# The order of VectorE's and ScalarE's work around two attentions

## The chip, the cores and the metric

One core of a Trainium2 chip runs the whole program: TensorE (PE) multiplies, VectorE (DVE), ScalarE (ACT) and GpSimd (POOL) work on vectors, SyncE (SP) issues the loads. The metric is device time of one execution in microseconds, median of several runs; lower is better.

## The reference

Two blocks run one after the other on 256 tokens of width 1024, all in float32. The first has two layers, each `x = x + gate * mixer(adaln_norm(x, c))`:

- layer 0, `nsa_mixer`: one projection gives queries, three pairs of keys and values, an output factor z and gates. Keys and values of one pair are compressed to 15 blocks by a small two-layer network; three attentions (over compressed blocks, selected blocks, a window) are weighted by the gates, multiplied with silu(z) and projected.
- layer 1, `dilated_mixer`: queries and keys are rotated (`rope`), 16 heads attend in three dilation patterns, the three groups are weighted by their log-sums, multiplied with silu(z) and projected.
- `adaln_norm` scales and shifts a normalised x by vectors that come from `silu(c) @ w_ada + b_ada`; they cost a product of one row with 1024 x 3072 weights per layer, and 1024 x 9216 for the second block.

The second block is a gated feed-forward, a hybrid mixer (convolution and gated delta rule) and another feed-forward. The change does not touch it.

## The kernel before, in words

**Products.** Every large product goes through a ring of six buffers in SBUF (`ring`). SP issues the loads in one fixed order of "units" (two chunks of 128 rows x 512 columns, 512 KB); unit u waits until unit u-6 is used up. For a product ScalarE rounds a unit to a high part (L566) and VectorE subtracts to get the low part (L571; for z's outputs GpSimd does it). TensorE then makes three products per chunk and tile of 128 tokens: weights' high part with the left side's high and low parts (L612, L614), and the low part with the left side's high part (L627). A unit has two chunks and two tiles: eight high products, then four low ones, so an output of four units has 48. High and low parts have four slots each.

**Sums.** For the vectors of `adaln_norm` VectorE multiplies weights from the ring by silu(c) and adds them up (L740, L746; "sums", eight steps for each vector n of 512 columns, two steps per unit), TensorE adds over the partitions (`ada_sum`, L777 or L780), and VectorE adds the bias or copies the gate row (`ada_collect`, L822 to L833). The sums' units stand between the product units in the ring's order, and `stream_to(engine, u)` makes an engine do all its work on units up to u in that order; `stream_ahead` goes two units past an output, or none with `more=0`. So the sums of vectors 11 and 12 lie between output 4 and output 5 of the dilated projection: for each engine's program the order is written out by hand, and each engine works strictly in it.

**Turns.** Queries and keys are turned by TensorE (`turn_tokens`, four 128 x 128 transposes a bank of PSUM, L689), in four banks' worth each. Two PSUM banks alternate, so the turn of bank b waits until bank b-2 has been copied out. Even banks are copied by ScalarE, odd ones by VectorE (`read_turns`, L702).

**First attention** (`nsa_dve`, `nsa_act`, `nsa_pe`). After the query projections TensorE turns the plain queries ("qp"), makes the compressed keys and values (L1738, L1743), turns the rotated queries ("qr") and scores all queries against the compressed keys (L1754, 32 small products). VectorE copies keys and values (L1422, L1426), masks the scores (L1440 to L1447), takes sums of the softmax (L1453 to L1457) and scales the results (L1467). Output 4 (half of z) is worked off in between. Three blocks of four sum steps (`some_ada`) are placed by hand: after the qr copies, after the mask, and ahead of L1467. Then the attention over selected blocks and window begins (L1204).

**Dilated attention** (`dil_dve`, `dil_act`, `dil_pe`). Outputs 0 to 3 are queries and keys; VectorE multiplies them with cosines and sines (L1336 to L1339), GpSimd adds (L1355). Outputs 4 and 5 are values, copied by ScalarE (L1877). TensorE turns all of the queries after output 4 and all of the keys after output 5. VectorE's order: low parts and sums up to output 5's second unit, gate row, query banks 1 and 3, everything up to the sums of vector 13, key banks 1 and 3, gate row. The attention (first scores at L1204) waits for all copies and for vector 11's gate row. Outputs 6 and 7 (z) are worked off beside it.

**Behind the dilated attention.** `by_halves` lays the turns of the result and the four partition sums 12 to 15 between the products of `dil_out` 0. VectorE makes the low parts of that output, then collects the four vectors, then (`residual_half_dve`) makes the low parts of output 1's first two units and multiplies output 0 by the gate (L898). `into_norm` runs output 1 by token tile: all four units for tile 0, then for tile 1.

Of the kernel before, what the change touches and what calls it, by code (L numbers as in the profile page):

```python
# [55 lines left out]
CMP_ADA = (4, 4, 4)  # L56
# [342 lines left out]
def build(nc, A, const_ap, out, last_block=2):  # L399
    ctx = ExitStack()  # L400
    with ctx:  # L401
# [114 lines left out]
        plan = Plan(stages)  # L516
# [187 lines left out]
        def read_turns(who, name, dst, banks):  # L704

            for b in banks:
                if turn_reader(name, b) == who:
                    await_turn(ENG[who], name, b)
                    copy(ENG[who], dst(b), turn_bank(name, b)).then_inc(turn_read[who], 1)
# [648 lines left out]
        def nsa_dve(dve, link):  # L1358
# [47 lines left out]
            def some_ada(n):  # L1406
                for _ in range(n):
                    ada_beside(6 + ada_done[0] // 8, ada_done[0] % 8)
                    ada_done[0] += 1
# [6 lines left out]
                    ins = dve.tensor_copy(hid_rep[:, c, g, :, :], src[:, g:g + 1, :].broadcast_to([P, HG, NCMP]))  # L1416
            ins.then_inc(hidden_spread, 1)
            read_turns("dve", "qp", lambda b: qpT[:, 2 * b:2 * b + 2, :].rearrange("p c t -> p (c t)"), range(2, 4))
            dve.wait_ge(cmp_kv_done, 1)
            for odd in range(2):  # L1420
                rows_of = slice(DH * odd, DH * odd + DH)
# [36 lines left out]
            if turn_reader("pc") == "dve":  # L1458
# [1 line left out]
                await_turn(dve, "pc")  # L1460
                dve.tensor_copy(p_cmpT.rearrange("p t g q -> p (t g q)")[0:n, :],
                                turn_bank("pc")[0:n, :]).then_inc(turn_read["dve"], 1)
            some_ada(CMP_ADA[2])
            for i in range(4):
                tt, g = i // 2, i % 2
                dve.wait_ge(cmp_pv_done, i + 1)
# [55 lines left out]
        def nsa_act(act):  # L1522
# [41 lines left out]
            read_turns("act", "qp", lambda b: qpT[:, 2 * b:2 * b + 2, :].rearrange("p c t -> p (c t)"), range(2))  # L1564
            hidden_rows(1)
            read_turns("act", "qp", lambda b: qpT[:, 2 * b:2 * b + 2, :].rearrange("p c t -> p (c t)"), range(2, 4))
            read_turns("act", "qr", lambda b: qrT[:, 2 * b:2 * b + 2, :].rearrange("p c t -> p (c t)"), range(4))
            stream_to("act", plan.outputs["nsa", 4][1][3])
            act.wait_ge(cmp_shifted, 1)
# [235 lines left out]
        def dil_dve(dve, link):  # L1805
            for j in range(4):
                rope_parts(dve, ("dil", j), lambda tt: gemm_bank("dil", j, tt)[:, :], 8)
            stream_ahead("dve", "dil", 4)
            ada_collect_up_to(11)
            read_turns("dve", "dil_q", lambda b: dil_qT[:, 2 * b:2 * b + 2, :].rearrange("p c t -> p (c t)"), range(4))  # L1810
            stream_to("dve", plan.outputs["ada", 13][1][-1])
            read_turns("dve", "dil_k", lambda b: dil_kT[:, 2 * b:2 * b + 2, :].rearrange("p c t -> p (c t)"), range(4))
            ada_collect_up_to(12)

            def weigh(grp):
# [51 lines left out]
            gated(1)  # L1867
            stream_to("dve", out_units[2])
            turned_left_dve(dve, "dil_o", range(2, 4))
            stream_ahead("dve", "dil_out", 0, 0)  # L1870
            ada_collect_up_to(16)

        def dil_act(act):
            for j in (4, 5):
                for tt in range(TT):
                    await_output(act, "dil", j, tt)
                    act.copy(dil_v[:, tt, 8 * (j - 4):8 * (j - 4) + 8, :], gemm_bank("dil", j, tt).rearrange(  # L1877
                        "p (h d) -> p h d", d=DH)).then_inc(bank_free["act", tt], 1)
                if j == 4:
                    read_turns("act", "dil_q", lambda b: dil_qT[:, 2 * b:2 * b + 2, :].rearrange("p c t -> p (c t)"), range(4))  # L1880
                if j == 5:
                    read_turns("act", "dil_k", lambda b: dil_kT[:, 2 * b:2 * b + 2, :].rearrange("p c t -> p (c t)"), range(4))
            dil_att.act(act, lambda p: beside_act(act, "dil", p + 2, p == 4, dil_z))
            act.wait_ge(lse_shifted, 1)
            act.activation(lse_e, lse, ACT.Exp, scale=-1.0).then_inc(lse_exp, 1)
            silu_z(act, "dil", dil_z)
            rounded_halves_act(act, "dil_o", plan.outputs["dil_out", 0][1], "dil", dil_z)
# [6 lines left out]
            rstd_pool(pool, 1)  # L1894

        def dil_pe(pe):
            for j in range(6):
                if j:
                    gemm(pe, "dil", j, from_lhs, "norm1", 512)
                if j in (3, 5):  # L1900
                    ada_sum(pe, 10 if j == 3 else 11)
                if j == 4:
                    pe.wait_ge(rope_done, 12)
                    turn_tokens(pe, "dil_q", lambda tt, c: dil_q[:, tt, 2 * c:2 * c + 2, :].rearrange("p h d -> p (h d)"), range(4))
                if j == 5:
                    pe.wait_ge(rope_done, 16)
                    turn_tokens(pe, "dil_k", lambda tt, c: dil_k[:, tt, 2 * c:2 * c + 2, :].rearrange("p h d -> p (h d)"), range(4))
            await_turns_read(pe, "dil_k", range(4))
            pe.wait_ge(mod_ready, 12)
            await_banks(pe, "dil", 4)  # L1910
            await_banks(pe, "dil", 5)
            products = beside_products(pe, "dil", (6, 7), "norm1", 12)
            dil_att.pe(pe, products, 108 - BEHIND)
            by_halves(pe, "dil_out", "dil_o", 2, lambda tt, c: dil_o[:, tt, 2 * c:2 * c + 2, :].rearrange("p h d -> p (h d)"),
                      products, range(12, 16))
            into_norm(pe, 1, from_lhs, "dil_o")
# [1114 lines left out]
```

## Time and profile before

| what | value |
|---|---|
| median of 3 runs | 1214.35 us (1213.56 to 1215.09) |
| the profiled execution | 1211.64 us, span 1209.8 us |
| mean granted TensorE clock | 0.979 |
| busy: TensorE, VectorE, ScalarE, GpSimd | 1118.7 us (92%), 859.6 (71%), 550.2 (45%), 154.4 (13%) |
| loads of `nsa_w_in` output 4 (four units) issued | 82.45 to 91.63 us |
| a load of `dil_w_in`, issue to landing, median | 4.7 us |

The span runs from the first to the last instruction. A busy share is an average over stages with different limits, so the timelines of single stretches say more. In a timeline row stand start and length in us, the engine, the line of the kernel, the operation, output and inputs, and how many instructions were merged; a bracket gives the idle time before the row and who ended it. Starts and ends of matmuls overlap, as they are pipelined.

### The profile page before, as it was taken

The page shows a single profiled execution, that of the slowest core. Times are in us where ns is not written, and L with a number is a line of the kernel's source. Part 1 is how long each engine was busy: PE and PEld are TensorE (multiplying, and loading weights), DVE is VectorE, ACT ScalarE, POOL GpSimd, SP SyncE. Part 2 cuts the span into 40 slices and gives each one's busy share as a digit, 9 for nine tenths or more (in the row PEclk, how much of TensorE's full clock was granted, in tenths as well). Part 3 has the DMA queues.
Part 4 walks back from the last instruction along what each step waited for, and adds up shares of the span by engine and source line. Part 5 has one row for each costly group of instructions (what it writes and reads, how often), then busy time and mean ns, then how long its engine had stood idle before and what let it go on. Part 6 is the DMA issues. An engine that isn't in the chain of part 4 may idle for free. (4 is left out here: it accounts for less than half of the span.)

```text
span 1209.8 us, 19664 instructions
## 1 busy us (share of the span) xinstructions
PE 1118.7 (92%) x7522; PEld 936.2 (77%) x7522; DVE 859.6 (71%) x1434; ACT 550.2 (45%) x989; POOL 154.4 (13%) x110
## 2 busy tenths in 40 slices
PE   5898899898998899999899999897888998999997
PEld 5676688686786788878688868787878876888886
DVE  5867788699675799955589746748585566955654
ACT  1353674533664534444477744442142435444542
POOL 0010231122312000001000012005041020000020
PEclk9998999999899999999999999889989999999999
DMA  8876346489553699966365544831101245956561
GB/s 321 293 253 209 117 131 226 125 273 296 179 166 107 212 344 344 335 212 194 112 199 178 157 139 135 286 118 38 37 19 56 87 140 164 324 173 209 162 187 69
DMA packets 143531, 221.63 MB, mean 183 GB/s; under 512 B 10865, under 2 KB 66757, under 8 KB 143311
## 3 DMA queue, kind: packets, MB, share of 16 engines
q1 hardware_dynamic: 140532, 216.39, 54.7%
q10 hardware_dynamic: 2907, 4.00, 0.9%
q8 instruction: 60, 0.98, 0.3%
q14 instruction: 32, 0.26, 0.1%
HBM read 219.30 MB, written 1.05 MB: 182 GB/s over the span
## 5 line engine op out<-in xcount | busy, mean ns | idle before, releaser
L566 ACT CAST w_parts<-ring 128x1024 fp32r<-128x1024 f32 (+2 forms) x288 | 290.5, 1036 | 263.5 <-DMA ring<-in_w_ffn_up 67.9
L571 DVE TENSOR_TENSOR w_parts<-ring,w_parts 128x1024 fp32r<-128x1024 f32 (+2 forms) x276 | 341.8, 1275 | 87.5 <-ACT w_parts L566 84.9
L612 PE MATMUL bank<-w_parts,lhs_hi 128*128 128x512 f32 (+2 forms) x960 | 384.7, 401 | 11.0 <-ACT w_parts L566 6.8
L614 PE MATMUL bank<-w_parts,lhs_lo 128*128 128x512 f32 (+2 forms) x960 | 375.5, 391 | 0.0
L627 PE MATMUL bank<-w_parts,lhs_hi 128*128 128x512 f32 (+2 forms) x960 | 264.5, 391 | 19.2 <-DVE w_parts L571 19.2
L627 PEld LDWEIGHTS bank<-w_parts,lhs_hi 128*128 128x128 f32 x960 | 179.0, 189 | 58.9 <-DVE w_parts L571 26.1
L612 PEld LDWEIGHTS bank<-w_parts,lhs_hi 128*128 128x128 f32 x960 | 183.5, 191 | 49.3 <-issue 14.0
L614 PEld LDWEIGHTS bank<-w_parts,lhs_lo 128*128 128x128 f32 x960 | 183.6, 191 | 32.6 <-issue 1.0
L746 DVE SCALAR_TENSOR_TENSOR ada_acc<-ring,c_act,ada_acc 128x512 f32<-128x512 f32 x203 | 164.9, 812 | 15.6 <-DMA ring<-in_ada_w 3.3
L612 PE MATMUL bank<-w_parts,up_hi 128*128 128x512 f32 x176 | 68.7, 390 | 0.0
L614 PE MATMUL bank<-w_parts,up_lo 128*128 128x512 f32 x176 | 68.5, 389 | 0.0
L907 POOL TENSOR_TENSOR x<-x,xn 128x512 f32<-128x512 f32 x10 | 17.6, 1778 | 396.9 <-DVE xn L898 396.9
L689 PE MATMUL bank<-const,arena 128*128 128x128 f32 (+2 forms) x318 | 46.0, 279 | 10.2 <-ACT arena L702 3.2
L689 PEld LDWEIGHTS bank<-const,arena 128*128 128x128 f32 (+2 forms) x318 | 37.6, 143 | 21.4 <-issue 5.8
L627 PE MATMUL bank<-w_parts,up_hi 128*128 128x512 f32 x176 | 48.4, 390 | 0.0
L1946 DVE TENSOR_TENSOR arena<-arena,bank 128x256 f32<-128x256 f32 x44 | 17.6, 418 | 37.9 <-ACT arena L1958 37.6
L2064 DVE SCALAR_TENSOR_TENSOR arena<-arena,cols 128x256 f32<-128x256 f32 x96 | 42.3, 482 | 2.3 <-ACT arena L2054 0.8
L1958 ACT ACTIVATE arena<-bank 128x256 f32<-128x256 f32 x44 | 16.0, 381 | 57.3 <-PE bank L627 56.5
L571 POOL TENSOR_TENSOR w_parts<-ring,w_parts 128x1024 fp32r<-128x1024 f32 x12 | 30.2, 2520 | 72.1 <-ACT w_parts L566 72.1
L2496 PE MATMUL bank<-arena 64*64 64x64 f32 x960 | 33.3, 219 | 6.2 <-issue 6.1
L612 PEld LDWEIGHTS bank<-w_parts,up_hi 128*128 128x128 f32 x176 | 33.0, 188 | 6.8
L614 PEld LDWEIGHTS bank<-w_parts,up_lo 128*128 128x128 f32 x176 | 33.0, 188 | 6.8
(358 smaller groups left out, 1388.7 us busy)
## 6 DMA issues: line engine op xcount, KB each, us to landing
ring<-in_w_ffn_up SPq DMA_DIRECT2D x176, 256.0 KB, 4.1
ring<-in_w_ada SPq DMA_DIRECT2D x72, 512.0 KB, 5.1
ring<-in_ada_w SPq DMA_DIRECT2D x48, 512.0 KB, 4.9
ring<-in_w_ffn_down SPq DMA_DIRECT2D x44, 512.0 KB, 4.6
ring<-in_w_in SPq DMA_DIRECT2D x44, 512.0 KB, 4.5
ring<-in_dil_w_in SPq DMA_DIRECT2D x32, 512.0 KB, 4.7
ring<-in_nsa_w_in SPq DMA_DIRECT2D x20, 512.0 KB, 4.9
ring<-in_w_in SPq DMA_DIRECT2D x20, 416.0 KB, 4.3
```

The costliest lines, as they stand in the source:

```text
L566: eng.copy(hi, raw).then_inc(hi_ready, 1)
L571: eng.tensor_tensor(lo, raw, hi.bitcast(F32), ALU.subtract).then_inc(lo_ready[who], 1)
L612: pe.matmul(b, x_hi, w, start=(k0 + k == 0), stop=False)
L614: mm = pe.matmul(b, x_lo, w, start=False, stop=False)
L627: mm = pe.matmul(bank[2 * plan.pair[o] + tt][:, 0:n], x_hi, lo[:, k * n:(k + 1) * n], start=False, stop=last_k)
L689: mm = pe.transpose(bank_of_turn(i)[0:mout, col:col + kin], src, ident[0:kin, 0:kin])
L746: ins = dve.scalar_tensor_tensor(acc, w, s, acc, ALU.mult, ALU.add)
L907: pool.tensor_tensor(x[:, tt, A_HALF], x[:, tt, A_HALF], y_gated[:, tt, :], ALU.add).then_inc(x_half, 1)
L1946: dve.tensor_tensor(up_h[:, j % 2, tt, :], up_a[:, j % 2, tt, :], gemm_bank(name + "_up", j, tt)[:, 256:512], ALU.mult).then_inc(bank_free ...
L1958: act.activation(up_a[:, j % 2, tt, :], gemm_bank(name + "_up", j, tt)[:, 0:256], ACT.Silu).then_inc(silu_done, 1)
L2064: ins = dve.scalar_tensor_tensor(a, p[:, h, tap:tap + T], tap_weight(b, tap, h), a, ALU.mult, ALU.add)
L2496: mm = pe.matmul(out[half, m * HALF:(m + 1) * HALF], left[half, m, :], right(half, m), start=True, stop=True)
```

## The change

Nothing is added to or taken from the arithmetic; instructions move.

1. First attention: VectorE's low parts of output 4's last two units, and one block of four sum steps (formerly ahead of L1467), stand right behind the plain queries' copies, ahead of the wait for the compressed keys. ScalarE makes the two high parts ahead of the rotated queries' copies.
2. Dilated attention: TensorE turns query banks 0 and 1 between output 4's products, after 24 and 36 of them; query banks 2 and 3 and key banks 0 and 1 between output 5's, after 8, 16, 28 and 40; key bank 2 behind output 5, then the partition sum of vector 11, then key bank 3. VectorE's and ScalarE's copies move to match: VectorE copies query bank 1 behind output 4's low parts and ahead of the sums of vectors 11 and 12, query bank 3 behind the gate row, key bank 1 behind output 5's low parts, key bank 3 behind the sums of vector 13.
3. Behind the dilated attention: the low parts of `dil_out` 1's first two units come ahead of collecting vectors 12 to 15.

```diff
--- before.py
+++ after.py
@@ -1416,6 +1416,8 @@
                     ins = dve.tensor_copy(hid_rep[:, c, g, :, :], src[:, g:g + 1, :].broadcast_to([P, HG, NCMP]))
             ins.then_inc(hidden_spread, 1)
             read_turns("dve", "qp", lambda b: qpT[:, 2 * b:2 * b + 2, :].rearrange("p c t -> p (c t)"), range(2, 4))
+            stream_to("dve", plan.outputs["nsa", 4][1][3])
+            some_ada(CMP_ADA[2])
             dve.wait_ge(cmp_kv_done, 1)
             for odd in range(2):
                 rows_of = slice(DH * odd, DH * odd + DH)
@@ -1460,7 +1462,6 @@
                 await_turn(dve, "pc")
                 dve.tensor_copy(p_cmpT.rearrange("p t g q -> p (t g q)")[0:n, :],
                                 turn_bank("pc")[0:n, :]).then_inc(turn_read["dve"], 1)
-            some_ada(CMP_ADA[2])
             for i in range(4):
                 tt, g = i // 2, i % 2
                 dve.wait_ge(cmp_pv_done, i + 1)
@@ -1564,6 +1565,7 @@
             read_turns("act", "qp", lambda b: qpT[:, 2 * b:2 * b + 2, :].rearrange("p c t -> p (c t)"), range(2))
             hidden_rows(1)
             read_turns("act", "qp", lambda b: qpT[:, 2 * b:2 * b + 2, :].rearrange("p c t -> p (c t)"), range(2, 4))
+            stream_to("act", plan.outputs["nsa", 4][1][3])
             read_turns("act", "qr", lambda b: qrT[:, 2 * b:2 * b + 2, :].rearrange("p c t -> p (c t)"), range(4))
             stream_to("act", plan.outputs["nsa", 4][1][3])
             act.wait_ge(cmp_shifted, 1)
@@ -1805,11 +1807,18 @@
         def dil_dve(dve, link):
             for j in range(4):
                 rope_parts(dve, ("dil", j), lambda tt: gemm_bank("dil", j, tt)[:, :], 8)
+            def turned_rows(name, d, b):
+                read_turns("dve", name, lambda b: d[:, 2 * b:2 * b + 2, :].rearrange("p c t -> p (c t)"), [b])
+
+            stream_to("dve", plan.outputs["dil", 4][1][3])
+            turned_rows("dil_q", dil_qT, 1)
             stream_ahead("dve", "dil", 4)
             ada_collect_up_to(11)
-            read_turns("dve", "dil_q", lambda b: dil_qT[:, 2 * b:2 * b + 2, :].rearrange("p c t -> p (c t)"), range(4))
+            turned_rows("dil_q", dil_qT, 3)
+            stream_to("dve", plan.outputs["dil", 5][1][3])
+            turned_rows("dil_k", dil_kT, 1)
             stream_to("dve", plan.outputs["ada", 13][1][-1])
-            read_turns("dve", "dil_k", lambda b: dil_kT[:, 2 * b:2 * b + 2, :].rearrange("p c t -> p (c t)"), range(4))
+            turned_rows("dil_k", dil_kT, 3)
             ada_collect_up_to(12)
 
             def weigh(grp):
@@ -1867,19 +1876,26 @@
             gated(1)
             stream_to("dve", out_units[2])
             turned_left_dve(dve, "dil_o", range(2, 4))
-            stream_ahead("dve", "dil_out", 0, 0)
+            stream_ahead("dve", "dil_out", 0)
             ada_collect_up_to(16)
 
         def dil_act(act):
+            def turned_rows(name, d, b):
+                read_turns("act", name, lambda b: d[:, 2 * b:2 * b + 2, :].rearrange("p c t -> p (c t)"), [b])
+
+            stream_to("act", plan.outputs["dil", 4][1][3])
+            turned_rows("dil_q", dil_qT, 0)
             for j in (4, 5):
                 for tt in range(TT):
                     await_output(act, "dil", j, tt)
                     act.copy(dil_v[:, tt, 8 * (j - 4):8 * (j - 4) + 8, :], gemm_bank("dil", j, tt).rearrange(
                         "p (h d) -> p h d", d=DH)).then_inc(bank_free["act", tt], 1)
                 if j == 4:
-                    read_turns("act", "dil_q", lambda b: dil_qT[:, 2 * b:2 * b + 2, :].rearrange("p c t -> p (c t)"), range(4))
+                    turned_rows("dil_q", dil_qT, 2)
+                    stream_to("act", plan.outputs["dil", 5][1][3])
+                    turned_rows("dil_k", dil_kT, 0)
                 if j == 5:
-                    read_turns("act", "dil_k", lambda b: dil_kT[:, 2 * b:2 * b + 2, :].rearrange("p c t -> p (c t)"), range(4))
+                    turned_rows("dil_k", dil_kT, 2)
             dil_att.act(act, lambda p: beside_act(act, "dil", p + 2, p == 4, dil_z))
             act.wait_ge(lse_shifted, 1)
             act.activation(lse_e, lse, ACT.Exp, scale=-1.0).then_inc(lse_exp, 1)
@@ -1894,17 +1910,32 @@
             rstd_pool(pool, 1)
 
         def dil_pe(pe):
-            for j in range(6):
-                if j:
-                    gemm(pe, "dil", j, from_lhs, "norm1", 512)
-                if j in (3, 5):
-                    ada_sum(pe, 10 if j == 3 else 11)
-                if j == 4:
-                    pe.wait_ge(rope_done, 12)
-                    turn_tokens(pe, "dil_q", lambda tt, c: dil_q[:, tt, 2 * c:2 * c + 2, :].rearrange("p h d -> p (h d)"), range(4))
-                if j == 5:
+            def dil_rows(d):
+                return lambda tt, c: d[:, tt, 2 * c:2 * c + 2, :].rearrange("p h d -> p (h d)")
+
+            for j in range(1, 4):
+                gemm(pe, "dil", j, from_lhs, "norm1", 512)
+            ada_sum(pe, 10)
+            steps = gemm_steps(pe, "dil", 4, from_lhs, "norm1", 512)
+            pe.wait_ge(rope_done, 12)
+            for b in range(2):
+                for _ in range(24 - 12 * b):
+                    next(steps)
+                turn_tokens(pe, "dil_q", dil_rows(dil_q), [b])
+            for _ in steps:
+                pass
+            steps = gemm_steps(pe, "dil", 5, from_lhs, "norm1", 512)
+            for name, b, n in (("dil_q", 2, 8), ("dil_q", 3, 8), ("dil_k", 0, 12), ("dil_k", 1, 12)):
+                for _ in range(n):
+                    next(steps)
+                if (name, b) == ("dil_k", 0):
                     pe.wait_ge(rope_done, 16)
-                    turn_tokens(pe, "dil_k", lambda tt, c: dil_k[:, tt, 2 * c:2 * c + 2, :].rearrange("p h d -> p (h d)"), range(4))
+                turn_tokens(pe, name, dil_rows(dil_q if name == "dil_q" else dil_k), [b])
+            for _ in steps:
+                pass
+            turn_tokens(pe, "dil_k", dil_rows(dil_k), [2])
+            ada_sum(pe, 11)
+            turn_tokens(pe, "dil_k", dil_rows(dil_k), [3])
             await_turns_read(pe, "dil_k", range(4))
             pe.wait_ge(mod_ready, 12)
             await_banks(pe, "dil", 4)
```

## Rows read from the trace of the kernel before

**Rows 1.** TensorE timeline, dilated turns: start us, us, what [idle before <- who ended it].

```profile
271.11 0.39 PE L614 MATMUL bank<-w_parts,lhs_lo 128*128 128x512 f32 x1
281.80 1.03 PE L689 MATMUL bank<-const,arena 128*128 128x128 f32 x8
...
286.10 0.66 PE L689 MATMUL bank<-const,arena 128*128 128x128 f32 x4 [2.13 <-DVE arena L702]
...
301.84 1.97 PE L689 MATMUL bank<-const,arena 128*128 128x128 f32 x8 [2.44 <-ACT arena L702]
305.37 0.80 PE L1204 MATMUL bank<-arena 64*128 64x128 f32 x4 [1.56 <-DVE arena L702]
```

**Rows 2.** Timeline of VectorE in the same stretch.

```profile
276.57 3.17 DVE L746 SCALAR_TENSOR_TENSOR ada_acc<-ring,c_act,ada_acc 128x512 f32<-128x512 f32 x4
...
282.49 2.36 DVE L571 TENSOR_TENSOR w_parts<-ring,w_parts 128x1024 fp32r<-128x1024 f32 x2
...
286.79 0.69 DVE L702 COPY arena<-bank 128x512 f32<-128x512 f32 x1 [0.75 <-PE bank L689]
...
293.27 7.60 DVE L746 SCALAR_TENSOR_TENSOR ada_acc<-ring,c_act,ada_acc 128x512 f32<-128x512 f32 x7
...
303.85 0.69 DVE L702 COPY arena<-bank 128x512 f32<-128x512 f32 x1 [2.38 <-PE bank L689]
304.45 0.68 DVE L833 TENSOR_SCALAR gate_row<-bank 128x512 f32<-128x512 f32 x1
```

**Rows 3.** Windows, all engines: length, busy us (instructions) per engine, granted clock, DMA.

```profile
298.00:306.00 8.00, 3.99 (x24) 3.09 (x24) 4.72 (x5) 4.37 (x6) 4.21 (x2) 0.74 0.83 272
306.00:346.00 40.00, 40.00 (x261) 31.48 (x260) 30.00 (x95) 24.85 (x80) 14.52 (x6) 0.97 0.58 185
```

**Rows 4.** Timeline of VectorE ahead of the first attention.

```profile
102.72 0.39 DVE L1422 COPY arena<-bank 64x30 f32<-64x30 f32 x2 [3.31 <-PE bank L1743]
...
104.32 0.68 DVE L702 COPY arena<-bank 128x512 f32<-128x512 f32 x1
...
108.63 0.48 DVE L740 TENSOR_SCALAR ada_acc<-ring,c_act 128x512 f32<-128x512 f32 x1
...
111.46 0.71 DVE L1440 TENSOR_TENSOR arena<-bank,const 128x240 f32<-128x240 f32 x2
...
121.20 1.28 DVE L1467 TENSOR_TENSOR arena<-bank,arena 128x512 f32<-128x512 f32 x2
```

**Rows 5.** Timeline of TensorE ahead of the first attention.

```profile
105.55 5.27 PE L1754 MATMUL bank<-arena 128*128 128x30 f32 x32
...
121.94 1.99 PE L1767 MATMUL bank<-arena 120*128 120x512 f32 x4 [2.65 <-DVE arena L1467]
...
125.75 0.49 PE L1204 MATMUL bank<-arena 64*128 64x128 f32 x4 [0.90 <-ACT arena L1595]
```

**Rows 6.** Timeline of VectorE behind the dilated attention.

```profile
369.78 0.23 DVE L822 TENSOR_TENSOR mod_shift<-bank,cols 128x4 f32<-128x4 f32 x2 [7.93 <-PE bank L777]
...
370.86 2.36 DVE L571 TENSOR_TENSOR w_parts<-ring,w_parts 128x1024 fp32r<-128x1024 f32 x2
...
374.33 4.16 DVE L571 TENSOR_TENSOR w_parts<-ring,w_parts 128x1024 fp32r<-128x1024 f32 x2
```

**Rows 7.** Timeline of TensorE behind the dilated attention.

```profile
372.14 0.73 PE L627 MATMUL bank<-w_parts,lhs_hi 128*128 128x512 f32 x2 [1.36 <-DVE w_parts L571]
...
378.55 0.74 PE L627 MATMUL bank<-w_parts,lhs_hi 128*128 128x512 f32 x2 [0.56 <-DVE w_parts L571]
```

**Rows 8.** Timeline of GpSimd beside the sums ahead of the dilated attention.

```profile
297.04 2.49 POOL L571 TENSOR_TENSOR w_parts<-ring,w_parts 128x1024 fp32r<-128x1024 f32 x1 [21.47 <-ACT w_parts L566]
```

**Rows 9.** Timeline of ScalarE ahead of the first attention.

```profile
98.16 0.58 ACT L702 COPY arena<-bank 128x512 f32<-128x512 f32 x1 [0.31 <-PE bank L689]
```

**Rows 10.** Timeline of ScalarE behind the dilated attention.

```profile
359.46 2.95 ACT L566 CAST w_parts<-ring 128x1024 fp32r<-128x1024 f32 x3
```

**Rows 11.** Window ahead of the first attention, columns as in rows 3.

```profile
108.00:110.00 2.00, 2.00 (x12) 2.00 (x11) 1.86 (x3) 0.27 (x1) 0.00 (x0) 0.50 0.50 140
```

## The prediction

> **What bounds the kernel now.** I read the engine shares first: TensorE is busy for 92% of the span, VectorE for 71%, so a reordering can only win where TensorE stands still. Next the timelines of the three places that the change touches, in order of size, one engine at a time, looking at the brackets: how long an engine stood before a row and who released it.
>
> Ahead of the dilated attention TensorE turns queries and keys after outputs 4 and 5 of the projection; it waits 2.13 us for VectorE's copy of a turned bank, 2.44 for ScalarE's, and 1.56 for VectorE's last copy before the first scores at 305.37 [rows 1]. That looks like a prize. But the reader should see who is late: from 276.57, where output 4's low parts are done, to the gate row that ends near 305.1, VectorE has one unbroken queue, with two holes only, 0.75 and 2.38 us [rows 2]. Once attention runs, TensorE is busy 40.00 of 40 us, while from 298 to 306 it was busy 3.99 of 8 at a mean granted clock of 0.74 [rows 3]. So attention takes nothing back: whatever delays its start delays the end.
>
> Ahead of the first attention VectorE stands 3.31 us for the compressed keys and later keeps TensorE waiting 2.65 us [rows 4, 5]. Behind the dilated attention VectorE stands 7.93 us for the sums that TensorE makes in the output product [rows 6]; only then do the next low parts start, and TensorE waits for the fourth of them at 378.55 [rows 7].
>
> **Part 1, dilated queries and keys.** Same instructions, other order. TensorE: output 4's second product is at 271.11 and its turns begin at 281.80, 47 products later, so 0.227 us each and a start at 270.88; four turns are half of the eight in 1.03 us, some 0.44 without the tail [rows 1].
>
> - Bank 1 of the queries is now turned after 36 products and bank 0's turn: 270.88 + 8.19 + 0.88 = 279.95, readable at about 280.15. VectorE has finished output 4's low parts at 276.57 (the next row starts there) and must now wait for that bank: 3.6 us.
> - Behind this waiting copy stand eight sum steps (276.57 to 282.49, 5.92 us) and output 5's first low parts (2.36 us for two) [rows 2]. With the copy at 0.60 the first low part is ready at 280.75 + 5.92 + 1.18 = 287.85. TensorE needs it after output 4 (282.67), eight products and a turn, at 284.93: a new stall of 3.0 us, where before the low parts ran ahead.
> - Eight products more put query bank 3 at 290.21. VectorE, done with its second low part (288.95) and the gate row (0.60), waits 0.9 us.
> - Then 24 products and two key turns: key bank 1 readable at 290.21 + 5.45 + 0.88 + 0.2 = 296.75. VectorE, with its copy and two more low parts, is there at 293.3: 3.4 us.
> - After that it has four steps of vector 12 and all of 13 before it may read key bank 3, and attention waits for that read and for the gate row behind it (the row at 304.45).
>
> Waits added 3.6 + 0.9 + 3.4 = 7.9; holes removed 0.75 + 2.38 = 3.13. VectorE's queue ends **4.7 us later**. Checked forwards: copy done 297.35, sums 3.1 + 8.0, copy and gate row 1.3, so scores at about 310.0 instead of 305.37: 4.6. ScalarE is no later: it must cast output 6's second unit ahead of key bank 2, and that load now waits for a sum step near 302; with 4.7 us for such a load (the table) and the cast it copies that bank near 309.
>
> Two costs have no row of their own. TensorE's new 3.0 us stall may bring the half clock: after the 2.44 us stall eight turns took 1.97 instead of 1.03 us [rows 1], and 0.74 over 8 us means about 4 us at 1.2 GHz [rows 3], which lengthens the two later waits by half of it: between 0 and 2.1, I take 0.6 (the 2.13 us stall brought no drop). And GpSimd's low parts of output 6 (2.49 us, [rows 8]) lie beside the sums: seven steps took 7.60 us in vector 13 where eight took 5.92 before, so one overlap costs about 2.2 [rows 2]. Before, one fell there; now the second may too, as the sums end later: 0 to 1.9, I take 0.5 (the copies at the end don't suffer). Neither goes below zero: a stall makes no clock faster, and the first overlap stays, as output 6's first load is released by a sum step near 298.9, is cast by 304.6 (4.7 and 1.0 later), and vector 13's steps run past 306. Part 1: **+5.8** (4.6 to 8.7).
>
> The Trainium skill (SBUF — State Buffer, section "Who interferes with whom") says that a vector instruction with two SBUF inputs and a GpSimd instruction that reads SBUF share a port, which the first holds for its whole length. The 7.60 us agree. By it a second low part started among the sums would be waited out in full, and the forecast would be about 1.4 higher, 1217.9.
>
> **Part 2, first attention.** ScalarE is free at 98.7 [rows 9] and casts the two units in 2 us (three took 2.95, [rows 10]); VectorE's two low parts then end near 102.0 and four sum steps (2.83, from 108.63 to 111.46) at 104.85. All that fills the hole before 102.72, but overruns it by 2.1: the copies and products for the compressed keys, 1.6 us, end at 106.45 and not 104.32 [rows 4]. Behind them wait the query copy, the last turn and the 32 score products, which start at 107.65, not 105.55 [rows 5]. These took 5.1 us, part of it at a granted clock of 0.50 [rows 11], so scores at about 113.1. VectorE meanwhile does four sums and stands 1.5. From its first mask row to the results were 9.74 us (111.46 to 121.20), now without the third block 6.9: results at 120.0, **1.2 to 1.4 earlier**, and attention's 125.75 with them. Were the score products at full clock, VectorE's own queue would set 118.5: -2.7. Were the 12 products behind them at half, about -0.5, and if the query turns slipped too, +0.3. I take -1.3. The loads of these units, needed 6 us earlier now, are issued by 91.6 (the table), 7 us ahead of the cast.
>
> **Part 3, dilated output.** The two low parts (2.28 us from 370.86 to the next row at 373.14) move into the 7.93 us hole; ScalarE has cast those units by 362.4 [rows 6, 10]. All behind the sums moves up by 2.28: the residual's first half, GpSimd's additions, and the pair that needs 4.16 us beside them, whose second one ends TensorE's last wait of the first token tile [rows 6, 7]. The norm chain hangs on that tile. **-2.3**; between -2.8, were the last wait (0.56) to go as well, and -1.4, were only TensorE's first stall (1.36 ahead of 372.14) to go. If the hole were gone the pair would cost its 2.28 again.
>
> **Sum.** 5.8 - 1.3 - 2.3 = +2.2 us. The profiled execution took 1211.64 (span 1209.8 and 1.8 around it), 2.7 below the median; I add to the median: 1214.35 + 2.2 = **1216.5**.
>
> **Rivals.**
>
> *A, both extra costs come whole.* Part 1 at 8.7: 1214.35 + 8.7 - 3.6 = 1219.5. For it: a 2.44 us stall was followed by half clock. Against: one of 2.13 was not.
>
> *B, the other side: TensorE and not VectorE is late at the queries.* If VectorE reached query bank 1 only when it is turned (from 280.15 on, 3.6 us later than in this profile), no wait would be added, both holes would close, and part 1 would give -3.1: 1214.35 - 3.1 - 1.3 - 2.3 = 1207.6. Between 276.57 and 280.15 it goes in proportion; from about 278.5 on the kernel is no slower. For it: TensorE's 6 us of waits in the same stretch. Against: VectorE's row at 276.57 has nothing left to do before that copy.
>
> *C, small terms all kind.* Score products at full clock and part 1 at its bare 4.6: 4.6 - 2.7 - 2.3 = -0.4, 1213.9. For it: the clock falls only in the course of those products; against: TensorE stands longer ahead of them now.
>
> **How the numbers follow.** Forecast 0.45, A 0.22, B in part or whole 0.18, C 0.15. A measurement of this kernel can tell about 0.2%, 2.4 us. The forecast's own spread (1215 to 1218) lies astride that edge: 0.25 slower, 0.20 same. A is slower; C same but for 0.02; B faster. So slower 0.47, same 0.33, faster 0.20. Range 1211.5 to 1220.5 leaves out B's better half and A's tail; the forecast's own is 1215 to 1218.
>
> **What would show it.** VectorE waiting some 3.5 us for a query turn right after output 4's low parts, and again for a key turn; TensorE waiting 3 us for a low part in output 5; first scores of the dilated attention 5 to 6 us later against their output 4; no wait on the key turns. In part 2 the compressed-key rows later but the results earlier; in part 3 the 7.93 us hole smaller by the two low parts. Wrong if VectorE doesn't wait at query bank 1, or if attention starts before its sums end.

## The result and the profile after

The changed kernel takes 1219.12 us (median of 5 runs, 1218.14 to 1221.04) against 1214.35 for the kernel before (5 runs beside it, 1213.56 to 1215.51): a ratio of 1.0045 with a 95% interval of 1.0023 to 1.0066, some 2.8 to 8.0 us slower. That lies in the range on record (1211.5 to 1220.5) and 2.6 us above the predicted 1216.5, nearest to rival A's 1219.5. The profiled execution took 1218.32 us with a span of 1216.5. The page's first part (engine, busy us, share of the span, instructions) shows the same work as before:

```profile
span 1216.5 us, 19663 instructions
PE 1117.9 (92%) x7522; PEld 936.5 (77%) x7522; DVE 861.0 (71%) x1434; ACT 550.5 (45%) x989; POOL 154.5 (13%) x110
```

So what was lost was lost in waits. Ahead of the dilated attention, VectorE (columns as in the rows of before; the brackets are what to read) now stands three times at a turn, where [rows 2] had two short holes:

```profile
280.10 0.69 DVE L702 COPY arena<-bank 128x512 f32<-128x512 f32 x1 [3.52 <-PE bank L689]
...
286.63 2.36 DVE L571 TENSOR_TENSOR w_parts<-ring,w_parts 128x1024 fp32r<-128x1024 f32 x2
...
292.06 0.69 DVE L702 COPY arena<-bank 128x512 f32<-128x512 f32 x1 [2.48 <-PE bank L689]
...
298.48 0.69 DVE L702 COPY arena<-bank 128x512 f32<-128x512 f32 x1 [3.46 <-PE bank L689]
...
302.70 9.59 DVE L746 SCALAR_TENSOR_TENSOR ada_acc<-ring,c_act,ada_acc 128x512 f32<-128x512 f32 x7
312.22 0.68 DVE L702 COPY arena<-bank 128x512 f32<-128x512 f32 x1
312.82 0.68 DVE L833 TENSOR_SCALAR gate_row<-bank 128x512 f32<-128x512 f32 x1
```

TensorE in the same stretch (against [rows 1]) waits for the first low part behind those sums, then for the end of VectorE's queue:

```profile
287.90 1.84 PE L627 MATMUL bank<-w_parts,lhs_hi 128*128 128x512 f32 x4 [2.80 <-DVE w_parts L571]
...
291.25 0.78 PE L689 MATMUL bank<-const,arena 128*128 128x128 f32 x4
...
313.70 0.80 PE L1204 MATMUL bank<-arena 64*128 64x128 f32 x4 [11.66 <-DVE gate_row L833]
```

Before, TensorE stood 1.56 us at that last place, for a copy [rows 1]. Two more things stretch the queue. In GpSimd's timeline the first two low parts of output 6 now lie beside vector 13's seven steps; before, only the one of [rows 8] lay wholly there:

```profile
305.31 2.83 POOL L571 TENSOR_TENSOR w_parts<-ring,w_parts 128x1024 fp32r<-128x1024 f32 x1 [29.81 <-ACT w_parts L566]
309.03 2.71 POOL L571 TENSOR_TENSOR w_parts<-ring,w_parts 128x1024 fp32r<-128x1024 f32 x1 [0.89 <-ACT w_parts L566]
```

And the windows (columns as in [rows 3]) show a granted clock of 0.72 in the 6 us around TensorE's new stall. The same four low products take 1.08 us elsewhere in this output and 1.84 here. In the last two windows TensorE has 0.30 us of work in 8, and then attention fills 40.00 of 40, as before: nothing is given back.

```profile
286.00:292.00 6.00, 4.10 (x13) 3.25 (x14) 3.58 (x4) 1.98 (x2) 0.00 (x0) 0.72 0.98 345
306.00:314.00 8.00, 0.30 (x2) 0.33 (x4) 7.35 (x5) 3.79 (x5) 4.85 (x2) 0.50 0.62 199
314.00:354.00 40.00, 40.00 (x253) 31.36 (x252) 29.07 (x94) 24.50 (x79) 14.51 (x6) 0.94 0.64 209
```

Ahead of the first attention VectorE (against [rows 4]) now works through the hole and reaches the compressed keys late, but makes the results (L1468, which was L1467) without a third block of sums in between:

```profile
101.33 2.36 DVE L571 TENSOR_TENSOR w_parts<-ring,w_parts 128x1024 fp32r<-128x1024 f32 x2 [0.33 <-ACT w_parts L566]
...
106.43 0.38 DVE L1424 COPY arena<-bank 64x30 f32<-64x30 f32 x2
...
114.86 0.72 DVE L1442 TENSOR_TENSOR arena<-bank,const 128x240 f32<-128x240 f32 x2 [1.24 <-PE bank L1756]
...
121.52 1.29 DVE L1468 TENSOR_TENSOR arena<-bank,arena 128x512 f32<-128x512 f32 x2
```

TensorE (against [rows 5]) pays 2.76 us for the late copy ahead of the score products and is spared the 2.65 us ahead of its last products (L1769, which was L1767):

```profile
108.77 0.66 PE L689 MATMUL bank<-const,arena 128*128 128x128 f32 x4 [2.76 <-DVE arena L702]
109.27 5.56 PE L1756 MATMUL bank<-arena 128*128 128x30 f32 x32
...
122.83 1.88 PE L1769 MATMUL bank<-arena 120*128 120x512 f32 x4
...
126.54 0.49 PE L1204 MATMUL bank<-arena 64*128 64x128 f32 x4 [0.91 <-ACT arena L1597]
```

Behind the dilated attention (VectorE, against [rows 6]) the hole has shrunk by the two low parts, 7.93 to 5.66, and L822 is followed at once by the gate:

```profile
378.93 0.23 DVE L822 TENSOR_TENSOR mod_shift<-bank,cols 128x4 f32<-128x4 f32 x2 [5.66 <-PE bank L777]
...
381.24 4.17 DVE L571 TENSOR_TENSOR w_parts<-ring,w_parts 128x1024 fp32r<-128x1024 f32 x2
386.23 0.69 DVE L924 TENSOR_TENSOR xn<-bank,gate_row 128x512 f32<-128x512 f32 x1 [0.82 <-PE bank L627]
```

**Stages.** Totals of single executions scatter by some microseconds (last section), so I cut each profile at rows that every version has and compare stages. Starts, from the timelines: *in*, VectorE's first rotation step (L1336) of the query projections' output 1; *att1*, first L1204; *sum10*, TensorE's sum of vector 10 (L780) ahead of dilated output 4; *att2*, first L1204 of the dilated attention; *sum12*, first L777 behind it; *x0*, L924 of token tile 0. All in us.

| kernel | in to att1 | att1 to sum10 | sum10 to att2 | att2 to sum12 | sum12 to x0 | x0 to end |
|---|---|---|---|---|---|---|
| before | 32.96 | 144.27 | 35.35 | 55.20 | 18.75 | 830.48 |
| after | 32.15 | 143.38 | 43.78 | 56.01 | 16.52 | 830.27 |
| e1 part 1 alone | 34.63 | 144.17 | 43.74 | 55.97 | 18.77 | 830.73 |
| e2 part 2 alone | 33.77 | 143.40 | 35.20 | 55.45 | 18.75 | 824.31 |
| e3 part 3 alone | 34.39 | 144.37 | 35.24 | 53.61 | 16.51 | 830.88 |
| e12 parts 2 and 3 | 33.80 | 143.40 | 35.83 | 56.56 | 16.52 | 831.04 |
| e5 | 34.39 | 144.30 | 37.41 | 56.11 | 18.75 | 831.68 |
| e4 | 34.56 | 144.39 | 33.38 | 56.16 | 18.75 | 834.73 |
| e6 | 32.97 | 144.35 | 41.50 | 55.54 | 18.75 | 831.23 |
| e7 | 31.27 | 143.38 | 35.52 | 55.14 | 18.75 | 829.99 |
| e13 | 31.23 | 143.37 | 35.63 | 56.54 | 16.52 | 830.02 |
| e10 | 35.48 | 141.80 | 29.13 | 57.30 | 18.76 | 824.87 |
| e11 | 31.24 | 143.44 | 29.13 | 53.71 | 16.51 | 823.93 |

The third column repeats to 0.7 us and the fifth to 0.1 among kernels that are alike there. The fourth doesn't: 53.6 to 56.6 in kernels whose dilated attention is untouched. The granted clock accounts for it. In windows of half a microsecond from the first scores on it is 0.50 for some 3.3 us before, 5.2 after and 6.3 in e12, and 1.00 throughout in e3 and e11; each of these stages is 53.6 to 53.7 plus a little under half of that time. Before, e3 and e12 have the same order ahead of that attention, so after's 0.8 us is not counted as a price of the change. With the first two columns summed, the old order gave 177.2 to 179.0 and part 2's 175.5 to 177.2.

### The profile page after: what moved, and what is told of

Read it like the earlier page. It is cut to its first block and busy times, and to the rows that moved or that the text cites. A ratio compares the mean times of both kernels' runs of the same rounds, so it can differ in the third digit from the quotient of the medians.

```text
span 1216.5 us, 19663 instructions
## 1 busy us (share of the span) xinstructions
PE 1117.9 (92%) x7522; PEld 936.5 (77%) x7522; DVE 861.0 (71%) x1434; ACT 550.5 (45%) x989; POOL 154.5 (13%) x110
## 5 line engine op out<-in xcount | busy, mean ns | idle before, releaser
L746 DVE SCALAR_TENSOR_TENSOR ada_acc<-ring,c_act,ada_acc 128x512 f32<-128x512 f32 x203 | 165.9, 817 | 14.6 <-DMA ring<-in_ada_w 3.7
```

The lines of the kernel that those rows point to most:

```text
L746: ins = dve.scalar_tensor_tensor(acc, w, s, acc, ALU.mult, ALU.add)
```

## The experiments

My theory: VectorE's strict queue sets the start of the dilated attention; each of its new waits, and whatever lengthens the sums behind them, comes whole to the end; parts 2 and 3 give back what was priced. Rivals: the turns among the products cost TensorE time of their own; the gains are lost again further on.

**e1, part 1 alone.** The changed kernel with parts 2 and 3 undone:

```diff
             read_turns("dve", "qp", ...)
-            stream_to("dve", plan.outputs["nsa", 4][1][3])
-            some_ada(CMP_ADA[2])
...
+            some_ada(CMP_ADA[2])
             for i in range(4):
...
-            stream_ahead("dve", "dil_out", 0)
+            stream_ahead("dve", "dil_out", 0, 0)
```

> Part 1 alone (queries and keys turned among products, with VectorE's and ScalarE's copies moved; the other two parts undone). Theory: part 1 carries all of the loss, through VectorE's waits for query bank 1 (3.5 us), query bank 3 (2.5) and key bank 1 (3.5), less the two holes it closes (3.1), and a second overlap of GpSimd's low parts with the sums (2): +8 to +9 us over the kernel before, some 1223. Rival: the loss is spread over the parts, and parts 2 and 3 cost too: then part 1 alone gives at most the whole +4.8.

Measured: 1223.6 us, ratio 1.0101 (1.0070 to 1.0132). The stage is 43.74 us, after's 43.78 and 8.4 above before's. By the stages part 1 alone is all of the loss, and neither other part makes it better or worse.

**e2, part 2 alone.** The kernel before with

```diff
             read_turns("dve", "qp", ..., range(2, 4))
+            stream_to("dve", plan.outputs["nsa", 4][1][3])
+            some_ada(CMP_ADA[2])
...
-            some_ada(CMP_ADA[2])
             for i in range(4):
...
             read_turns("act", "qp", ..., range(2, 4))
+            stream_to("act", plan.outputs["nsa", 4][1][3])
```

> Part 2 alone (first attention: two low parts and one block of four sum steps ahead of the wait for the compressed keys). Theory: the hole of 3.3 us is filled, the scores come 2 us later, the results 0.8 to 1.3 earlier; -0.8 to -1.7 us. Rival: what the changed kernel's profile shows here is only a different start of that execution (its rows begin 1.6 us later): 0.

Measured: 1216.0, ratio 1.0008 (0.9984 to 1.0033). The total tells nothing of 2 us. The stages do: *att1 to sum10* is 143.4 in every kernel with the early low parts and 144.2 to 144.4 in the others (but for e10, 141.8, the one profile without a half-clock stretch between 227 and 237), and *in to att1* is 33.77 against 32.96 to 35.48.

**e3, part 3 alone.**

```diff
-            stream_ahead("dve", "dil_out", 0, 0)
+            stream_ahead("dve", "dil_out", 0)
```

> Part 3 alone (two low parts of dil_out 1 ahead of collecting the four vectors). Theory: -2.3 us, the whole pair of low parts leaves the path to token tile 0; VectorE's wait for the sums falls from 7.9 to 5.7. Rival: the norm or the feed-forward behind it gives it back by waiting for its loads: 0.

Measured: 1213.42, ratio 1.0000 (0.9975 to 1.0025): again no total to be read. The stage is 16.51 against 18.75, so 2.24 us, in every kernel that has this line. This profile also bears on part 1. In it TensorE fell to half clock at a wait for query bank 3's turn (granted clock 0.50 from 288 to 294):

```profile
288.18 1.12 PE L689 MATMUL bank<-const,arena 128*128 128x128 f32 x4 [1.97 <-DVE arena L702]
```

It reached the sum of vector 11 at 30.4 us behind that of vector 10, not 27.5 as before, and the first scores still came at 35.24 (before 35.35): TensorE had some 3 us to spare there.

**e12, parts 2 and 3 together,** both diffs above on the kernel before.

> Parts 2 and 3 together, part 1 left as it was before. My theory, that the three parts add up and that part 1 alone carries the loss: stages as in the single runs, first attention 0.7 to 0.8 us earlier, the stretch from it to vector 10's sum about 0.9 shorter, the one ahead of the products of dil_out (sum of vector 12 to the residual's first tile) 16.5 instead of 18.75, sum -3.9 us, 1210.5 against 1214.4. Rival, that gains of two or three microseconds at these places are given back in the second block: within 1 us of before.

Measured: 1212.33, ratio 0.9988 (0.9970 to 1.0007), -3.6 to +0.8 us. The stages came as foreseen (33.80, 143.40, 16.52); in this execution attention took 56.56. The interval leaves the theory and the rival open: inconclusive as a total, right by stages.

**e5, one wait undone.** Part 1 alone, VectorE copying query bank 1 behind the sums:

```diff
-            stream_to("dve", plan.outputs["dil", 4][1][3])
-            turned_rows("dil_q", dil_qT, 1)
             stream_ahead("dve", "dil", 4)
+            turned_rows("dil_q", dil_qT, 1)
             ada_collect_up_to(11)
```

> Part 1 as it is, but VectorE reads query bank 1 behind output 5's first low parts instead of ahead of the sums: one of the two long waits is taken away, that for key bank 1 is left. Measured by the stretch from the sum of vector 10 to the first scores (35.2 to 35.4 us before, 43.7 to 43.8 with part 1). Theory (VectorE's waits add up): the wait of 3.5 and TensorE's stall with its half clock go, a wait of 1.4 for query bank 3 and one of 3.4 for key bank 1 stay: 37 to 39 us. Rival (one long wait alone does the damage, at query bank 1): back to 35.4 or less.

Measured (one run, 1218.53): stage 37.41, so 6.3 of the 8.4 us hang on this one copy. VectorE's timeline:

```profile
290.27 0.69 DVE L702 COPY arena<-bank 128x512 f32<-128x512 f32 x1 [1.45 <-PE bank L689]
...
296.70 0.69 DVE L702 COPY arena<-bank 128x512 f32<-128x512 f32 x1 [3.47 <-PE bank L689]
...
300.91 7.84 DVE L746 SCALAR_TENSOR_TENSOR ada_acc<-ring,c_act,ada_acc 128x512 f32<-128x512 f32 x7
```

With the copy went its own wait (3.52 us in e1), TensorE's stall with its half clock (the wait at query bank 3 fell from 2.47 to 1.45) and the second overlap with GpSimd (7.84 us for seven steps, not 9.60): 3.5, 1.0 and 1.8, together the 6.3.

**e4, both long waits undone.** As e5, and key bank 1 copied after vector 13's first unit:

```diff
-            stream_to("dve", plan.outputs["dil", 5][1][3])
+            stream_to("dve", plan.outputs["ada", 13][1][0])
             turned_rows("dil_k", dil_kT, 1)
```

> Part 1's order of TensorE and ScalarE, but VectorE reads query bank 1 only after output 5's first low parts, and key bank 1 after the first two sum steps of vector 13: it never arrives ahead of a turn. Theory (VectorE's queue is the path, and only its waits cost): both holes of before close, none is added: -3 us, about 1211, first scores of the dilated attention some 3 us earlier than before. Rival (turns among products cost TensorE itself, by changing between kinds of product eight times): slower than before, by +3 or more.

Measured: 1213.28, ratio 1.0001 (0.9981 to 1.0021), stage 33.38. The stage gained 1.97 on before, not 3: a miss of 1 us. VectorE still stood 1.47 us at query bank 3, which I had not counted:

```profile
289.49 0.69 DVE L702 COPY arena<-bank 128x512 f32<-128x512 f32 x1 [1.47 <-PE bank L689]
```

TensorE's timeline shows that the turns were not late: all was turned by 299.5, and TensorE then stood for VectorE.

```profile
286.91 1.18 PE L627 MATMUL bank<-w_parts,lhs_hi 128*128 128x512 f32 x4
...
288.86 0.60 PE L689 MATMUL bank<-const,arena 128*128 128x128 f32 x4
...
292.07 0.60 PE L689 MATMUL bank<-const,arena 128*128 128x128 f32 x4
...
298.88 0.60 PE L689 MATMUL bank<-const,arena 128*128 128x128 f32 x4
305.36 0.80 PE L1204 MATMUL bank<-arena 64*128 64x128 f32 x4 [5.88 <-DVE gate_row L833]
```

Against the first rival: the turns at 288.86 and 292.07 in this timeline lie 3.21 us apart with 12 products between, of 0.2275 us each (2.73), so a turn in the stream costs 0.48, against the half of 1.03 it had in [rows 1].

**e6, GpSimd held back.** Part 1 alone, the low parts on GpSimd released by the gate row:

```diff
             rope_add(pool, ("dil", j), ...)
+            pool.wait_ge(mod_ready, 12)
             stream_ahead("pool", "dil", 7, 0)
```

> Part 1 as it is, but GpSimd begins output 6's low parts only after the gate row of vector 11, so that they no longer lie beside the sums of vector 13. Theory (the two overlaps cost the sums about 4 us): the seven steps of vector 13 fall from 9.6 to 5.4 us, the stretch from the sum of vector 10 to the first scores from 43.7 to 39.5 to 40; attention may give a part back where it waits for those low parts. Rival (the steps wait for their weights, not for GpSimd): no change, 43.7.

Measured (one run, 1220.65): stage 41.50. VectorE, the price of the overlaps:

```profile
304.54 5.68 DVE L746 SCALAR_TENSOR_TENSOR ada_acc<-ring,c_act,ada_acc 128x512 f32<-128x512 f32 x7
...
310.74 0.68 DVE L833 TENSOR_SCALAR gate_row<-bank 128x512 f32<-128x512 f32 x1
```

Seven steps take 5.68 us alone, 7.60 to 7.84 with one low part of GpSimd beside them, 9.59 with two: 1.75 to 2.2 each. The Trainium skill (SBUF — State Buffer, "Who interferes with whom") has the two engines share a port that one holds for a whole instruction; the trace agrees, at somewhat less than GpSimd's own 2.3 to 2.8 us each. The stage fell by 2.2 and not by the 3.7 to 4.2 expected, as a wait that VectorE's queue had hidden took over. ScalarE's timeline names it:

```profile
310.68 1.04 ACT L566 CAST w_parts<-ring 128x1024 fp32r<-128x1024 f32 x1 [3.73 <-DMA ring<-in_dil_w_in]
311.63 1.06 ACT L1889 COPY arena<-bank 128x512 f32<-128x512 f32 x2
312.59 0.60 ACT L702 COPY arena<-bank 128x512 f32<-128x512 f32 x1
```

The cast of output 6's second unit waits for its load, and key bank 2's copy stands behind it, 40.8 us behind vector 10's sum, as it had stood 40.1 behind it in e1; scores at 313.28 instead of 0.9 after the gate row, 311.6, which would have been a stage of 39.8.

**e7, part 2's low parts without its sums.** Part 2 alone, the third block of sums joined to the first:

```diff
             stream_to("dve", plan.outputs["nsa", 4][1][3])
-            some_ada(CMP_ADA[2])
...
             some_ada(CMP_ADA[0])
+            some_ada(CMP_ADA[2])
             dve.wait_ge(cmp_scored, 1)
```

> Part 2 in another form: only the two low parts go ahead of the wait for the compressed keys, the third block of sum steps joins the first, behind the query copies. Measured from the first rotation row of output 1 to the first scores of the first attention (34.4 to 34.6 us in executions with the old order on this chip, 33.8 with part 2). Theory (part 2 overruns its hole by 2 us and delays the scores; the low parts alone fit it): scores as early as before, results 2 us earlier: 32.4 to 32.8. Rival (the order of the blocks makes no difference, as VectorE's sum of work is the same): 33.8.

Measured (one run, 1208.64): *in to att1* 31.27, better than expected by over 1 us. VectorE now waits 0.61 us for the compressed keys and is in time for the query copy:

```profile
102.67 0.39 DVE L1423 COPY arena<-bank 64x30 f32<-64x30 f32 x2 [0.61 <-PE bank L1745]
...
106.83 4.04 DVE L746 SCALAR_TENSOR_TENSOR ada_acc<-ring,c_act,ada_acc 128x512 f32<-128x512 f32 x5
```

So part 2's overrun, foreseen as 2.1 us, is what kept its gain small: the four sums belong under the score products, not ahead of the keys.

**e13, the same with part 3.**

> Parts 2 and 3, but with part 2's four sum steps joined to the first block of four, behind the copies of the compressed keys and rotated queries, instead of ahead of them; part 1 left out. My theory, that part 2's low parts belong in VectorE's wait and its sums do not: from output 1's rotation to the first attention 31.3 to 31.5 us (33.0 before, 32.2 to 33.8 with the sums ahead), the next stage 143.4 as with part 2, dil_out 16.5; sum about -4.8 to -5.5, 1209. Rival, that the first attention then waits for something else and only part 2's order of sums changes: 32.2 or more, no better than parts 2 and 3 as they stand.

Measured: 1209.4, ratio 0.9959 (0.9939 to 0.9979); stages 31.23, 143.37, 16.52. As the theory had it.

**e10, part 1 repaired.** e4, with VectorE's copies later, vector 13's last sums behind the gate row, and ScalarE's casts behind key bank 2:

```diff
             ada_collect_up_to(11)
+            stream_to("dve", plan.outputs["dil", 5][1][2])
             turned_rows("dil_q", dil_qT, 3)
...
-            stream_to("dve", plan.outputs["ada", 13][1][-1])
+            stream_to("dve", plan.outputs["ada", 13][1][2])
             turned_rows("dil_k", dil_kT, 3)
             ada_collect_up_to(12)
+            stream_to("dve", plan.outputs["ada", 13][1][-1])
...
-                    await_output(act, "dil", j, tt)
+                    (await_output if j == 4 else await_tile)(act, "dil", j, tt)
...
                     turned_rows("dil_k", dil_kT, 2)
+            stream_to("act", BESIDE_UNITS["dil"][1])
```

> Part 1 alone, repaired: the turns stand among the products as in the change, but VectorE copies query bank 1 behind the sums of vectors 11 and 12's first half, query bank 3 behind output 5's third low part, key bank 1 after the first unit of vector 13 and key bank 3 after its third, with vector 13's last steps beside attention, and ScalarE's cast no longer ahead of key bank 2. My theory, that the loss of part 1 is VectorE's queue and not the turns' places: from vector 10's sum to the first scores about 29 us (35.3 before, 43.8 in the change), total about 6 below before, 1208. Rival, that turns among products cost TensorE time of their own or that the attention gives the gain back: stage above 33, or total within 2 us of before.

Measured: 1208.71, ratio 0.9956 (0.9929 to 0.9984), stage 29.13: with the same places of the turns as in the change, 14.6 us less than in it (some of that because vector 13's last two steps now lie in attention). The rival that the turns' places cost falls. Part of the gain was lost again in attention (57.30): VectorE's first two moved sums met GpSimd's low parts there and held up the masks, for which TensorE waited 2.02 us, and some 3.4 us at half clock followed. The order alone doesn't cost this: in e11, which shares it, the same two sums took 2.76 us, TensorE didn't wait, and the stage is 53.71. The sums in e10, TensorE's wait in e10, the sums in e11:

```profile
298.88 4.78 DVE L746 SCALAR_TENSOR_TENSOR ada_acc<-ring,c_act,ada_acc 128x512 f32<-128x512 f32 x2
```

```profile
304.83 0.49 PE L1204 MATMUL bank<-arena 64*128 64x128 f32 x4 [2.02 <-DVE arena L1254]
```

```profile
296.26 2.76 DVE L746 SCALAR_TENSOR_TENSOR ada_acc<-ring,c_act,ada_acc 128x512 f32<-128x512 f32 x2
```

**e11, all three, repaired:** e10, e7's order and part 3.

> A version made from the findings: turns among products as in part 1, but VectorE never arrives ahead of a turn (query bank 1 behind output 5's first low parts, query bank 3 behind its third, key bank 1 behind two steps of vector 13, key bank 3 and the gate row ahead of the last two steps), ScalarE copies key bank 2 ahead of output 6's high parts; part 2 in the form with the joined block; part 3 as it is. Theory (VectorE's queue is the path): the stretch to the first scores of the dilated attention 30 to 31 us (35.3 before), -2 in the first attention, -2.2 behind: -8 us in all, about 1206. Rival (interleaving costs TensorE): the stretch at 33.4 or more, -5 at best.

Measured: 1202.39 (1192.53 to 1206.49), ratio 0.9914 (0.9893 to 0.9935), 8 to 13 us below before: it beats both kernels. Stages 31.24, 29.13, 16.51. In its TensorE timeline first scores wait 1.63 us for the last copy, as they did 1.56 in [rows 1]:

```profile
296.55 0.49 PE L1204 MATMUL bank<-arena 64*128 64x128 f32 x4 [1.63 <-DVE arena L702]
```

## Why the prediction came out as it did

**The chain of part 1 was right.** VectorE's waits were 3.52, 2.48 and 3.46 us for a predicted 3.6, 0.9 and 3.4; the copy of query bank 1 ended at 280.71 (280.75), TensorE's new stall was 2.80 (3.0), key bank 2 was copied at 309.82 (near 309), and both of [rows 2]'s holes closed. Rival B, TensorE late at the queries, fell with the first of these; e10 shows that its gain was to be had, but only with VectorE's copies placed later.

**The step that failed is the pricing of the two extras,** "I take 0.6" and "I take 0.5". The stage lengthened by 8.43 (43.78 less 35.35), against 4.65 bare and 5.8 in all. Key bank 1's copy began at 298.48, 1.7 after the predicted 296.75; from its end to the scores were 14.61 us (299.09 to 313.70) where the prediction had 12.65 (297.35 to 310.0), 2.0 more. The first is the half clock: the eight products between the stall and query bank 3's turn took 3.35 us (287.90 to 291.25), and 1.95 in e4, where no stall stood ahead (286.91 to 288.86), which is most of the 1.6 that the second wait grew by. The second is the second GpSimd overlap (9.59 against 7.60). Both came almost whole, as rival A had it (8.7): by its mechanism the outcome is A, held at 0.22, and not the forecast. e5 shows that both hung on one copy: with it the stall, the half clock and the second overlap went together. I had priced them as two small chances. How the second overlap hangs on the copy was not tried by itself: GpSimd's second low part began 6.3 us behind the start of the seven steps, against 7.1 before and 7.2 in e5, and its own load follows a sum step. The ground for the low price of the half clock, that the 2.13 us stall brought no drop, was weak: in e3 one of 1.97 us at the same turn was followed by one. The length of a stall doesn't decide it alone.

**Part 2** gave 0.8 ahead of attention (predicted 1.3): the score products took 5.56 us instead of 5.1 and began at 109.27, 14.88 behind *in*, as foreseen (107.65 on before's scale, 14.86). A further 0.9 came behind the start of attention, which I had not seen. In the windows of attention's beginning, first before, then after, TensorE is back at full clock:

```profile
126.00:134.00 8.00, 6.74 (x46) 4.90 (x45) 6.50 (x28) 5.23 (x21) 2.35 (x1) 0.79 0.05 5
```

```profile
126.00:134.00 8.00, 5.71 (x46) 4.26 (x47) 6.54 (x28) 6.24 (x24) 2.35 (x1) 1.00 0.05 7
```

The 2.65 us that TensorE stood ahead of its last products [rows 5] are gone, and the low clock that followed them with it. That the one caused the other was not tried by itself; in every profile with that wait (2.65 to 3.17 us) (before, e1, e3 to e6, e10) a half-clock stretch begins between 121 and 131, and in those without it (after, e2, e7, e11 to e13) there is none from 119 to 227.

**Part 3** gave 2.24 for 2.3, with TensorE's waits as named.

**The sum.** By stages 8.4 - 0.8 - 0.9 - 2.2 = +4.5, the measured +4.8. The 2.3 us between the forecast's +2.2 and this are the two extras (2.6 too small), part 2's share at attention (0.5 too large) and its share behind (0.9 not foreseen). That last share is luck: without it the sum would have been 3.2 off.

## What to carry to other kernels

Before moving a copy forward in an engine that is itself late, compare the moment when the engine would reach it with the moment when its input is there: a wait in a strict queue is paid by everything behind it, and here one copy cost 6.3 us (e5) and a second another 4.0 (e4). Price what can follow such a wait together and not as separate small chances: here the starved engine's lower clock and the new overlap both went with one copy (e5). And put work into a hole only as much as fits: of part 2's steps the low parts fitted, the four sums overran, and moving these under other work was worth another 0.9 us (e7 against the changed kernel) to 2.5 (against e2).

## What the hardware showed beside

- Executions of one and the same kernel scatter more than the prediction's 0.2%: 29 of the kernel before on one chip took 1205.04 to 1217.66 us. The untouched second block took 824.3 us in e2's profile and 834.7 in e4's, with 775 and 781 us of TensorE busy at mean clocks of 0.99 and 0.98 (the windows of that stretch). Windows of 1 us hold some 24 us at half clock in the first and 34 in the second; half of that difference is 5 of the 10.4 us. What decides the rest, and where the half clock falls, stays open; stages that are compared row by row are touched only where such a stretch lies in them, as at the start of the dilated attention.
- *In to att1* has two levels in the old order, 32.96 and 34.4 to 35.5, by where the half clock falls: in e1, e3 to e5 and e10 on the last products ahead of attention, in the kernel before and e6 on attention's first ones. Two kernels' profiles must be compared at like levels.
